# An encoder layer fed by one weight stream: convolution and gates between the two halves of the keys, memory's chain behind the first output projection

### Which function is being tuned?

```python
def token_mix(x, mem, ...):
    proj = x @ w_in
    c_h, c_b, c_c, dq, dk, dv, mq, gl = jnp.split(proj, IN_SPLITS, axis=-1)
    y = depthwise_conv3(c_c * c_h, conv_w)
    out_a = (c_b * y) @ w_conv_out
    # 8 heads of differential attention: p = softmax(q1 k1 + bias) - lam * softmax(q2 k2 + bias)
    att = diff_attention(q1, q2, k1, k2, v, rel_bias, lam)
    out_b = (rms_norm(att, subln_g) * (1.0 - lam_init)).reshape(B, S, DIFF_V) @ w_diff_out
    mk, mv = jnp.split(mem @ w_mem_kv, 2, axis=-1)      # 4 heads of 256
    p = softmax((mq * MEM_DH ** -0.5) @ mk^T)
    out_c = (p @ mv).reshape(B, S, MEM_W) @ w_mem_out
    ga, gb, gc = jnp.split(sigmoid(gl + b_gate), 3, axis=-1)
    return (ga * out_a + gb * out_b + gc * out_c) @ w_o

x = layer_norm(alpha * x + token_mix(x, mem, ...))
x = layer_norm(alpha * x + square(relu(x @ w_mlp1)) @ w_mlp2)
```

### What was edited?

Only the two lists and one bank number differ. Of ORDER, the convolution (cc0, ch0, cb0) and two gate blocks (gl0, gl1) come between the first keys with their scores and the second keys; scores and exponentials go in pairs; mix_x goes with mq, gl3 and mk; memory's scores and mixing come later, with gl5 and out0, and behind out0. STREAM is brought into the same order. The functions that use the lists are as they were.

```diff
 STREAM = """
-xT 0; dk0 0; xT 1; dk0 1; dq0 0; dq0 1; cc0 0; cc0 1; ch0 0; ch0 1; dk1 0; dk1 1; dq1 0; dq1 1; cc1 0; cc1 1;
-ch1 0; ch1 1; cb0 0; cb0 1; xr 0; xr 1; cb1 0; cb1 1; gl0 0; gl0 1; gl1 0; gl1 1; mq0 0; mq0 1; mq1 0; mq1 1;
-mk0 0; mk1 0; mk0 1; mk1 1; mT 0; gl2 0; gl2 1; dv0 0; dv1 0; dv0 1; dv1 1; gl3 0; gl3 1; mr 0; out0_0 0; out0_0 1;
-out0_1 0; out0_1 1; gl4 0; gl4 1; mv0 0; mv0 1; mv1 0; mv1 1; gl5 0; gl5 1; out1_0 0; out1_0 1; out1_1 0; out1_1 1;
+xT 0; dk0 0; xT 1; dk0 1; cc0 0; cc0 1; ch0 0; ch0 1; dq0 0; dq0 1; cb0 0; cb0 1; gl0 0; gl0 1; gl1 0; gl1 1;
+dk1 0; dk1 1; cc1 0; cc1 1; ch1 0; ch1 1; dq1 0; dq1 1; cb1 0; cb1 1; gl2 0; gl2 1; mq0 0; mq0 1; mq1 0; mq1 1;
+xr 0; xr 1; gl3 0; gl3 1; mk0 0; mk1 0; mk0 1; mk1 1; gl4 0; gl4 1; gl5 0; gl5 1; out0_0 0; out0_0 1; out0_1 0; out0_1 1;
+mT 0; dv0 0; dv1 0; dv0 1; dv1 1; mr 0; mv0 0; mv0 1; mv1 0; mv1 1; out1_0 0; out1_0 1; out1_1 0; out1_1 1;
 out2_0 0; out2_0 1; out2_1 0; out2_1 1; wo0 0; wo0 1; wo1 0; wo1 1;
 up0 0; up0 1; up1 0; up1 1; down0 0; down0 1; up2 0; up2 1; down1 0; down1 1; up3 0; up3 1; down2 0; down2 1;
...
 ORDER = """
 chunk dk0 0; bias 0; bias 1
 chunk dk0 1; lam; kT 0; kT 1; kT 2; kT 3
+chunk cc0 0
+chunk cc0 1; stage cc0
+chunk ch0 0
+chunk ch0 1; stage ch0
 chunk dq0 0
 chunk dq0 1; stage dq0
-chunk cc0 0; fold dq0; band 0
-chunk cc0 1; stage cc0; scores 0; exp 0; diag 0
-chunk ch0 0; scores 1; exp 1; diag 1; turn_p 0
-chunk ch0 1; stage ch0; scores 2; exp 2; diag 2; turn_p 1; band 1
-chunk dk1 0; conv_turn 0; scores 3; exp 3; diag 3; turn_p 2
-chunk dk1 1; conv 0; turn_p 3; kT 4; kT 5; kT 6; kT 7
+chunk cb0 0; fold dq0; conv_turn 0; conv 0; band 0
+chunk cb0 1; stage cb0; scores 0; scores 1; exp 0; exp 1
+chunk gl0 0; fold cb0; diag 0; diag 1; band 1
+chunk gl0 1; stage gl0; turn_p 0; turn_p 1; scores 2; scores 3; exp 2; exp 3
+chunk gl1 0; fold gl0; diag 2; diag 3
+chunk gl1 1; stage gl1; turn_p 2; turn_p 3
+chunk dk1 0; fold gl1
+chunk dk1 1; kT 4; kT 5; kT 6; kT 7
+chunk cc1 0
+chunk cc1 1; stage cc1
+chunk ch1 0
+chunk ch1 1; stage ch1
 chunk dq1 0
 chunk dq1 1; stage dq1
-chunk cc1 0; fold dq1
-chunk cc1 1; stage cc1; scores 4; exp 4; diag 4
-chunk ch1 0; scores 5; exp 5; diag 5; turn_p 4
-chunk ch1 1; stage ch1; scores 6; exp 6; diag 6; turn_p 5
-chunk cb0 0; conv_turn 1; scores 7; exp 7; diag 7; turn_p 6; conv 1
-chunk cb0 1; stage cb0; turn_p 7
-chunk cb1 0; fold cb0; mix_x 0
-chunk cb1 1; stage cb1; mix_x 1
-chunk gl0 0; fold cb1
-chunk gl0 1; stage gl0; mix_x 2
-chunk gl1 0; fold gl0
-chunk gl1 1; stage gl1; mix_x 3
-chunk mq0 0; fold gl1
-chunk mq0 1; stage mq0; mix_x 4
-chunk mq1 0; fold mq0
-chunk mq1 1; stage mq1; mix_x 5
-chunk mk0 0; fold mq1; z_stage 0 0; mix_x 6
-chunk mk1 0; z_fold 0 0; z_stage 1 0; mix_x 7
-chunk mk0 1; z_fold 1 0; z_stage 0 1
-chunk mk1 1; z_fold 0 1; z_stage 1 1
-chunk gl2 0; z_fold 1 1; m_scores 0
-chunk gl2 1; stage gl2; m_scores 1
-chunk dv0 0; fold gl2; m_turn 0
-chunk dv1 0; m_turn 1; mix_mem 0
-chunk dv0 1; stage dv0; mix_mem 1
-chunk dv1 1; stage dv1; mix_mem 2
-chunk gl3 0; att_turn 0; mix_mem 3
-chunk gl3 1; stage gl3; att_turn 1
-chunk out0_0 0; fold gl3
-chunk out0_0 1; stage out0_0
-chunk out0_1 0; fold out0_0; lnrow 0
-chunk out0_1 1; stage out0_1; lnrow 1
-chunk gl4 0; fold out0_1
-chunk gl4 1; stage gl4; lnrow 2
-chunk mv0 0; fold gl4; lnrow 3
-chunk mv0 1; stage mv0
+chunk cb1 0; fold dq1; conv_turn 1; conv 1
+chunk cb1 1; stage cb1; scores 4; scores 5; exp 4; exp 5
+chunk gl2 0; fold cb1; diag 4; diag 5
+chunk gl2 1; stage gl2; turn_p 4; turn_p 5; scores 6; scores 7; exp 6; exp 7
+chunk mq0 0; fold gl2; diag 6; diag 7
+chunk mq0 1; stage mq0; turn_p 6; turn_p 7
+chunk mq1 0; fold mq0; mix_x 0
+chunk mq1 1; stage mq1; mix_x 1
+chunk gl3 0; fold mq1; mix_x 2
+chunk gl3 1; stage gl3; mix_x 3
+chunk mk0 0; fold gl3; mix_x 4
+chunk mk1 0; z_stage 0 0; mix_x 5
+chunk mk0 1; z_fold 0 0; z_stage 1 0; mix_x 6
+chunk mk1 1; z_fold 1 0; z_stage 0 1; mix_x 7
+chunk gl4 0; z_fold 0 1; z_stage 1 1
+chunk gl4 1; stage gl4; z_fold 1 1
+chunk gl5 0; fold gl4
+chunk gl5 1; stage gl5; m_scores 0
+chunk out0_0 0; fold gl5; m_scores 1
+chunk out0_0 1; stage out0_0; m_turn 0
+chunk out0_1 0; fold out0_0; m_turn 1
+chunk out0_1 1; stage out0_1
+chunk dv0 0; fold out0_1; mix_mem 0
+chunk dv1 0; mix_mem 1
+chunk dv0 1; stage dv0; mix_mem 2
+chunk dv1 1; stage dv1; mix_mem 3
+chunk mv0 0; att_turn 0
+chunk mv0 1; stage mv0; att_turn 1
 chunk mv1 0; fold mv0
-chunk mv1 1; stage mv1
-chunk gl5 0; fold mv1
-chunk gl5 1; stage gl5
-chunk out1_0 0; fold gl5
+chunk mv1 1; stage mv1; lnrow 0; lnrow 1; lnrow 2; lnrow 3
+chunk out1_0 0; fold mv1
 chunk out1_0 1; stage out1_0
 chunk out1_1 0; fold out1_0
 chunk out1_1 1; stage out1_1
...
     if step[1][:2] == "mk":
-        return (2 * step[2] + int(step[1][2]),)
+        return ((2 * step[2] + int(step[1][2]) + 2) % 4,)
     return (0, 1, 2, 3) if step[2] == 0 else ()
```

### Where does the old version spend its time?

One profiled execution on the slowest core, in us unless ns is written; L12 is line 12 of the kernel. 1 busy time (PEld: TensorE's weight loads), 2 busy tenths in 40 slices (PEclk: granted clock), 3 DMA queues, 4 the chain that ended last, 5 costly groups with the idle time before them and its releaser, 6 DMA issues.

```text
span 357.1 us, 4826 instructions; the slowest of 8 cores (353.7 to 357.1 us)
## 1 busy us (share of the span) xinstructions
PE 326.0 (91%) x2082; PEld 166.3 (47%) x2082; DVE 49.3 (14%) x129; ACT 49.5 (14%) x112; POOL 4.3 (1%) x12
## 2 busy tenths in 40 slices
PE   4999999999999999999999999999977999766662
PEld 2434435454535644544578765466524455223220
DVE  0020134030123300000121110001232000000004
ACT  1000112010112211211211332221110000000000
POOL 1001000000000000000000000000000000000000
PEclk9999999999999999999999999999996999999998
DMA  6999999995799999999699999999999999999980
GB/s 160 278 325 302 277 356 327 342 342 193 196 316 336 347 337 349 338 295 264 218 291 326 347 339 343 348 339 348 341 330 302 337 351 335 350 344 342 345 287 30
DMA packets 16916, 109.54 MB, mean 307 GB/s; under 512 B 1942, under 2 KB 2454, under 8 KB 4222
## 3 DMA queue, kind: packets, MB, share of 16 engines
q1 hardware_dynamic: 16464, 107.89, 91.9%
q0 software_dynamic: 432, 1.35, 1.4%
HBM read 108.95 MB, written 0.28 MB: 306 GB/s over the span
## 4 chain that ended last, share of the span: by engine, by line
PE 72%; DMA 22%; SPq 3%; DVE 2%; issue 1%; DVEq 0%
PE acc L775 32%; DMA raw<-stream 22%; PE part L795 12%; PE part L948 8%; PE acc L886 3%; PE part L775 3%; PE turn L930 2%; PE part L986 2%; PE turn L911 2%; PE turn L965 2%; PE turn L936 2%; PE turn L993 1%; SPq L426 1%; SPq L435 1%; PE turn L917 1%
## 5 line engine op out<-in xcount | busy, mean ns | idle before, releaser
L775 PE MATMUL acc<-raw,xo 128*64 128x256 f32 x512 | 66.7, 389 | 0.0
L795 PE MATMUL part<-raw,raw 128*128 128x512 f32 x128 | 58.3, 615 | 5.2 <-DMA raw<-stream 5.1
L775 PEld LDWEIGHTS acc<-raw,xo 128*64 128x64 f32 x512 | 32.2, 136 | 25.6 <-issue 14.1
L795 PEld LDWEIGHTS part<-raw,raw 128*128 128x128 f32 x128 | 24.9, 198 | 35.6 <-issue 35.3
L775 PE MATMUL acc<-raw,x 128*64 128x256 f32 x256 | 32.4, 406 | 6.7 <-DMA raw<-stream 6.0
L775 PE MATMUL part<-raw,h 128*64 128x512 f32 x128 | 30.6, 601 | 8.3 <-DMA raw<-stream 8.3
L948 PE MATMUL part<-pT,raw 128*128 128x512 f32 x64 | 29.3, 600 | 0.0
L775 PEld LDWEIGHTS acc<-raw,x 128*64 128x64 f32 x256 | 19.2, 146 | 21.7 <-DMA raw<-stream 10.0
L775 PEld LDWEIGHTS part<-raw,h 128*64 128x64 f32 x128 | 8.2, 136 | 22.3 <-DMA raw<-stream 12.1
L948 PEld LDWEIGHTS part<-pT,raw 128*128 128x128 f32 x64 | 11.5, 190 | 13.4 <-issue 13.4
L886 PE MATMUL acc<-raw,xo 128*32 128x128 f32 x256 | 13.6, 285 | 0.0
(11 more groups left out here) (119 smaller groups left out, 219.4 us busy)
## 6 DMA issues: line engine op xcount, KB each, us to landing
raw<-stream SPq DMA_DIRECT2D x99, 1024.0 KB, 18.9
raw<-stream SPq DMA_DIRECT2D x8, 256.0 KB, 6.7
band<-bias_rows POOLq DMA_DIRECT2D x2, 512.0 KB, 15.3
raw<-stream SPq DMA_DIRECT2D x2, 512.0 KB, 31.8
xo<-xo SPq DMA_DIRECT2D x1, 264.0 KB, 12.2
rows<-x_rows POOLq DMA_DIRECT2D x1, 256.0 KB, 7.8
out<-rows SPq DMA_DIRECT2D x2, 128.0 KB, 2.0
table_sb<-table SPq DMA_DIRECT2D x1, 185.0 KB, 10.2
```

What stands on the lines that cost most here:

```text
L775: mm = pe.matmul(dst[a * T:(a + 1) * T], stationary[a], moving[a], start=start, stop=stop)
L795: mm = pe.matmul(part[f][:], w[:, cols], tile(raw[SLOT[CHUNK_NO["xT", half]]], k), start=half == 0 and k == 0, stop=half == 1 and k == KH - 1)
```

### What were the times without the change?

| | |
|---|---|
| time, median of 3 runs | 360.14 us (359.34 to 361.03) |
| profiled execution | 359.33 us, span of its slowest core 357.1 us |
| TensorE busy | 326.0 us, 91% |
| VectorE, ScalarE busy | 49.3 us, 49.5 us |
| DMA | 109.54 MB, mean 307 GB/s |
| chain that ended last | PE 72%, DMA 22% |

### Did it help?

Faster: a run takes 1.3% less time than it did.

The changed kernel takes 355.84 us (median; 354.62 us the shortest) against 360.44 us for the kernel before, measured beside it: ratio 0.9865, 95% interval 0.9822 to 0.9908, 4.6 us faster. Executions in which part of the cores was disturbed are left out of all ratios; where most of a kernel's executions were disturbed, the text gives the mean span of its cores with a mean clock of 0.96 or more instead, and says so.

What follows compares the result with a forecast made beforehand. The weight stream's standstills for want of free buffers set the end: 18.5 us of stream minus 14 us of TensorE gives 4.5, less 0.5 us idle; 360.1 - 4, given as 356.2 us, range 352.8 to 359.9.

Steps and rivals of the forecast that it cites:

- 36 chunks instead of 30: At the last mix_x: six more chunks done by then let the stream be six items, 18.5 us, further.
- both stops: Stream standing still for want of buffers, at the second keys (7.7 us) and under mix_x (5.4 us); 13 us together.
- The first stop: At 80 to 100 us, second keys: 7.7 us of stream lost; six chunks put before them should nearly remove it.
- TensorE's cost of the six chunks: Before the last mix_x: gl2, gl3 and two of mk cost 14 us, about 2 us of it folds.
- 15 us of waits: At the end, TensorE waits for the stream in two MLP products, 6.7 and 8.3 us, so the gain reaches the time.
- The last two terms: TensorE's 14 us for six chunks, leaving 4.5 us net; and its 15 us of end waits, putting that on the path.
- The waits that were feared: Scores 0 behind convolution and band copy, shared PSUM banks: 0.5 us counted; at worst 3 us idle each half, 362 us.

### Why was the prediction right, and where some of its terms were not?

The forecast was 356.2 us, and 355.84 us was measured.

**The main cause.** The gain comes from how far the weight stream is when the last matmul of mix_x (probabilities times x) ends. Before, 48 items of 1 MB have been issued by then, and the 49th waits for exactly that end, at 175.3 us. After the change 54 have, and the end is at 187.7 us. Six items are 18.5 us of stream for 12.4 us of time, so the rest of the stream comes 6.1 us earlier. Behind that point the stream moves 331 GB/s in the next 52 us in both kernels, so nothing is added later. The prediction had this step, that 36 chunks instead of 30 stand before that point and that the net counts, not the sum of both stops. It holds. With the old order up to the last turned scores and only the new one behind them (36 chunks before the end of mix_x), the whole 8 us stop at the second keys stays in place, and the ratio is 0.9841 (0.9781 to 0.9902). With convolution and gates between the two halves of the keys but the old order behind, and 13 buffers, that stop is 3.5 us, again 48 items go, and the ratio is 1.000 (0.9971 to 1.0029).

The count is a limit and not always what binds. The kernel with only the new order behind the last turned scores may have 55 items out before the end of mix_x, for which the count would give an estimated 9.2 us, and it gained 5.9: its stream did not stand still under mix_x (344 GB/s at 180 to 190 us) and was held back by its 8 us stop at the second keys instead.

**The first stop was to vanish nearly.** On the slowest core it did not: it moved from 80 to 100 us to 100 to 110 us and shrank from 7.7 to 4.8 us. On core 3 it did (315 GB/s at 100 to 110 us, 0.7 us), with nearly the same span, 352.5 against 353.2 us. It made no difference to the time, because a stream that comes early to the last mix_x waits there. In the kernel before with one buffer fewer the first stop was 4.6 us longer, and the spans stayed at 358.1 us.

**TensorE's cost of the six chunks was taken as 14 us; it was 12.4.** So the stream gained 6.1 us and not 4.5. Of the 14, 8.3 + 3.9 us are the chunks' matmuls at their measured durations; the 2 us added for folds were too much. Why so little of the folds shows in the distance was not resolved.

**TensorE was said to have 15 us of waits for the stream to give at the end.** This is the step that failed. On the slowest core before, it had (6.7 + 8.3 us in the two MLP products). But two of the eight cores of that execution ran the MLP at a granted clock of 0.81, and one of them had only 1.6 + 1.0 us of waits for the stream; they were hidden, since the stream ended no sooner. After the change six of the eight had 0.81, and there TensorE waits no more for the stream: the stream is through at 340 us and TensorE works to 346.2. Over the three executions of the changed kernel that count, cores with a mean clock of 0.96 or more have a mean span of 348.8 us, those between 0.92 and 0.96 have 352.6. The slowest core gives the time, so up to 3.8 us of the possible gain went there. With only the new order behind the last turned scores, on two chips where the cores compared had 1.00 in the MLP, the mean spans were 5.9 and 6.3 us shorter than before. The clock was compared between cores only; no run set it.

The last two terms were off in opposite directions, by about 2 us each in the profiled execution (6.1 us of stream for 4.5, and 3.9 us of span for the 6.1). The forecast time came that close because they cancel; the sign and the mechanism do not rest on that.

**The waits that were feared** (scores behind the convolution and the band copy, 3 us in each half) did not come: TensorE's busy time is full from 10 to 230 us. A new wait of 1.3 us stands behind the copy of memory's mixed rows.

**What stays open.** The half of the change that brings the gain holds both the gates put before mix_x and memory's chain behind the first output projection. They were not run apart. The trace credits what stands before the end of mix_x: by then six items more have been moved, and behind it, where memory's chain lies, the stream has the same rate in both kernels (331 GB/s). Nor was the changed kernel with its 14 buffers run on one chip with either half alone, so whether the order up to the last turned scores adds anything to the one behind it is not measured; the ratios of the whole change, 0.9865 (0.9822 to 0.9908), and of the later half, 0.9841 (0.9781 to 0.9902), do not tell them apart.

The page "DMA: Bandwidth & Descriptors" of the Trainium skill, in "Where 436 GB/s comes from", gives some 358 GB/s as what HBM has for one core. This case's unhindered stretches are a little below it, 340 to 350 GB/s.

### What carries over to other kernels?

In a kernel fed by one stream through a ring of buffers, find the last point where the stream waits for a buffer, count the items issued before it, and compare a change by items times the time of one, minus the time by which the point moves. Stops ahead of that point are given back at it, so shortening them brings nothing and lengthening them costs nothing, as long as the stream still stands still at that point. Once a change leaves no stop there, as the new order behind the last turned scores alone did (no loss under mix_x, 8.3 us at the second keys), the stop ahead of it is what costs, and the count promises too much. Before counting on the waits of another engine behind the stream, look at every core's waits and clock, not only at the slowest core's.

### What did the runs show that was not expected?

The granted clock in the MLP was 0.81 of full speed on six cores and 1.00 on two, in one execution; 0.81 is neither of the two levels of 1.2 and 2.4 GHz. On core 2 it came after the idle of TensorE around the first normalisation (7.72 us busy of 10 at 260 to 270 us, a clock of 0.66 at 270 to 280) and held to the end, with TensorE busy all the time from 280 us on. The Trainium skill, page "TensorE: Matmul & The Clock Gate", section "Seeing it yourself", names a peak-current limiter that takes a die's clock to 13/16, 1.95 GHz. The level agrees with the 0.81; but cores 4 and 5 stood at 1.00 while 6 and 7, of the same die, stood at 0.81, so here it went by pairs of cores. On cores 4 and 5 the clock had fallen in the same idle (0.59 on core 5) and was back at 1.00 from 280 us on. In the runs on two other chips the cores whose windows were read had 1.00 in the MLP.

One buffer fewer of 14 cost the kernel before nothing: mean spans of 358.1 us with both. The changed kernel with 13 was 3.0 us below that, where its count with 14 gives 6.1; it was not run with 14 on that chip, so the 3 us that the buffer is worth there are an estimate from the counts, 53 against 54. Whether a buffer is worth anything is decided by which item waits at the binding point, and a change of order can make a buffer count that did not.
